# MLA weighted sums: four groups a head of 256 query columns in place of two of 512

## The chip, the cores and the metric

The kernel runs on one core of a Trainium2 chip. The metric is the device time of one launch in microseconds, the median of several runs. Times written as a point, such as 2609.62, are microseconds from the start of the profiled execution's span.

## The reference, cut to what matters

The whole program is four mixer layers (gated linear attention, dilated window attention, differential attention, MLA), each with projections and norms. The change touches MLA alone, whose core is

```python
sc = (einsum('bqhd,bkhd->bhqk', q_nope, k_nope) + einsum('bqhr,bkr->bhqk', q_pe, k_pe)) * scale
p = softmax(sc, axis=-1)                      # 8 heads, 1024 queries x 1024 keys
o = einsum('bhqk,bkhd->bqhd', p, v)           # v: 1024 keys x 128 for each head
o = o.reshape(b, s, MLA_WIDTH) * silu(z)
```

All is float32, and the result has to agree with a float32 reference.

## The kernel before, in words

To keep float32's accuracy on TensorE's single-pass float32r form, every operand is split in a high part (rounded to float32r) and a low part (what is left), and each product is three matmuls: high by high, high by low, low by high. The f32 products of other phases (without float32r) show as records of their own: each such matmul has two of them, with a weight load each.

`mla_phase` (line 2250 on) writes the program of each engine by hand, with semaphores. There are 8 heads, and for each head 8 query tiles n of 128 queries. TensorE's order in one head is that of `head` (line 2340):

- `scores(h, n)`: 10 matmuls of 512 columns into one half of the tensor `at` (lines 2332 to 2337). VectorE then takes the row maximum (L2499) and negates and scales it (L2501), ScalarE takes the exponential (L2446) with the row sum, VectorE the reciprocal (L2495), and GpSimd multiplies (L2298). The result p[n % 2] lies in the former `rope_cos` and `rope_sin` buffers, which is how the trace names it.
- `turn_p(n)`: 8 transposes of 128 x 128 (L2359), in two rounds r = 2n and 2n + 1 of four, into three PSUM banks in turn. ScalarE copies each round to `pt_hi` (L2435, named `x_hi` in the trace) and VectorE writes the remainder to `pt_lo` (L2484), which counts the semaphore `pt_evac`. `pt_hi` and `pt_lo` have room for four query tiles, so tile n takes the place of tile n - 4.
- `output(half)` (line 2362): the weighted sum for four query tiles, 512 columns. For each of 8 key tiles there are three matmuls, v_hi by pt_hi, v_hi by pt_lo and v_lo by pt_hi (L2367 to L2369), 24 in all, into the single PSUM bank `out`.
- `take_output(half)` (VectorE, L2489) multiplies the gate in `o_t` by `out` and counts `o_taken`.
- `project_q`, `project_k`, `project_v` for the next head run in the present head's end (L132 to L134).

So the order of TensorE in a head is: scores 1, the transposes of v, then for n = 2 to 7 scores n and turn_p n - 2, with output(0) between scores 6 and turn_p 4; then project_q's first half, turn_p 6, project_q's second half, project_k's first half, turn_p 7, project_k's second half, project_v's first, output(1), the next head's scores 0 and project_v's second half. The last head has no projections, so behind turn_p 5 come turn_p 6, turn_p 7 and output(1) alone.

VectorE's order in an iteration n is: reciprocal of tile n - 1, maximum of tile n, `lower_p(n - 2)`, and at n = 7 then `take_output(0)`. `take_output(1)` is the last of the head. ScalarE's order is `take_p(n - 2)`, then the exponential of tile n. At n - 2 = 0 and 4 `take_p` waits for the output group that read the buffer last (`pv_done`).

Of the kernel before, what the change touches and what calls it, by code (L numbers as in the profile page):

```python
# [27 lines left out]
P = 128  # L28
# [3 lines left out]
NT = S // P  # L32
# [2217 lines left out]
def mla_phase(nc, g):  # L2250
# [5 lines left out]
    with ExitStack() as ctx:  # L2256
# [12 lines left out]
        m = semaphores(nc, "mla_", names)  # L2269
# [37 lines left out]
        @block.tensor  # L2307
        def _(pe):
            def project(bank, u, k_tiles, first_block, halves, signal):
                for half in halves:  # L2310
                    project_half(nc, g, bank[:, cols[half]], u, half, g.lat_hi, g.lat_lo, k_tiles, first_block,
                                 signal=signal if half == halves[-1] else None)

            def project_q(u, halves=(0, 1)):
                project(q_bank, u, range(N_Q), 0, halves, m.proj_done if 1 in halves else None)

            def project_k(u, halves=(0, 1)):
                project(k_bank, u, range(N_Q, N_Q + N_KV), N_Q, halves, m.proj_done if 1 in halves else None)

            def project_v(u, halves=(1, 0)):  # L2320
                project(v_bank, u, range(N_Q, N_Q + N_KV), N_Q + N_KV, halves, g.slot_done if 0 in halves else None)

            def scores(h, n):
                if n == 0:
                    pe.wait_ge(m.lo_ready, h + 1)
                elif n >= 2:
                    pe.wait_ge(m.exps, h * NT + (n - 1))
                tile = slice(n * P, (n + 1) * P)
                for half in range(2):
                    c = cols[half]  # L2330
                    dst = at[:, (n % 2) * S:(n % 2 + 1) * S][:, c]
                    nc.tensor.matmul(dst, q_hi[:, tile], k_hi[:, c], start=True, stop=False)
                    nc.tensor.matmul(dst, q_hi[:, tile], k_lo[:, c], start=False, stop=False)
                    nc.tensor.matmul(dst, q_lo[:, tile], k_hi[:, c], start=False, stop=False)
                    q_rot = pe_both[:, h, tile]
                    nc.tensor.matmul(dst, q_rot, g.k_pe_hi[:, c], start=False, stop=False)
                    mm = nc.tensor.matmul(dst, q_rot, g.k_pe_lo[:, c], start=False, stop=True)
                mm.then_inc(m.s_done, 1)

            def head(h, last):  # L2340
                u = h % 2

                def turn_v():
                    pe.wait_ge(m.vt_copied, h + 1)
                    for t in range(NT):
                        mm = nc.tensor.transpose(v_bank[:, t * P:(t + 1) * P], v_t[:, t * P:(t + 1) * P], g.ident[:, :])
                    mm.then_inc(m.vt_done, 1)

                def turn_p(n):

                    pe.wait_ge(m.p_ready, h * NT + (n + 1))
                    for r in (2 * n, 2 * n + 1):
                        if r == 0:
                            pe.wait_ge(m.v_ready, h + 1)
                        elif r >= 3:
                            pe.wait_ge(m.pt_evac, h * R + (r - 2))
                        for t in range(4):
                            col = (4 * (r % 2) + t) * P
                            mm = nc.tensor.transpose(turn(r)[:, t * P:(t + 1) * P], p[n % 2][:, col:col + P], g.ident[:, :])  # L2359
                        mm.then_inc(m.t_done, 1)  # L2360

                def output(half):

                    pe.wait_ge(m.pt_evac, h * R + (half + 1) * (R // 2))
                    pe.wait_ge(m.o_taken, h * 2 + (half + 1))
                    for t in range(NT):
                        nc.tensor.matmul(out, v_hi[:, t, :], pt_hi[:, t, :], start=(t == 0), stop=False)  # L2367
                        nc.tensor.matmul(out, v_hi[:, t, :], pt_lo[:, t, :], start=False, stop=False)
                        mm = nc.tensor.matmul(out, v_lo[:, t, :], pt_hi[:, t, :], start=False, stop=(t == NT - 1))  # L2369
                    mm.then_inc(m.pv_done, 1)  # L2370

                scores(h, 1)
                turn_v()
                for n in range(2, NT):
                    scores(h, n)
                    if n == 6:
                        output(0)
                    turn_p(n - 2)
                if not last:
                    pe.wait_ge(g.w_ready, h + (s0 + 4))  # L2380
                    pe.wait_ge(m.exps, h * NT + (NT - 1))
                    project_q(1 - u, (0,))
                turn_p(NT - 2)
                if not last:
                    project_q(1 - u, (1,))
                    pe.wait_ge(m.exps, h * NT + NT)
                    project_k(1 - u, (0,))
                turn_p(NT - 1)
                if not last:
                    project_k(1 - u, (1,))  # L2390
                    pe.wait_ge(m.pt_evac, h * R + (R - 2))
                    project_v(1 - u, (1,))
                output(1)
                if not last:
                    scores(h + 1, 0)
                    project_v(1 - u, (0,))

            pe.wait_ge(g.w_ready, s0 + 3)
            project_q(0)
            project_k(0)  # L2400
            project_v(0, (1,))
            scores(0, 0)
            project_v(0, (0,))
            for h in range(MLA_HEADS):
                head(h, h == MLA_HEADS - 1)

        @block.scalar
        def _(act):
            for j in range(PAIRS):
                for c in range(2):  # L2410
                    hi = nc.scalar.copy(pe_both[own[c], 2 * j + c, :], q_pe[own[c], j, :])
                hi.then_inc(m.pe_hi_ready, 1)

            def take_q(h):
                act.wait_ge(m.proj_done, h * 2 + 1)
                nc.scalar.copy(q_hi, q_bank).then_inc(m.hi_ready, 1)

            def take_k(h):
                act.wait_ge(m.proj_done, h * 2 + 2)
                nc.scalar.copy(k_hi, k_bank).then_inc(m.hi_ready, 1)  # L2420

            def take_v(h):
                act.wait_ge(g.slot_done, h + (s0 + 3))
                nc.scalar.copy(v_t[:, :], v_bank).then_inc(m.vt_copied, 1)

            def head(i, u, last):
                h = i * 2 + u

                def take_p(n):

                    if n % 4 == 0:
                        act.wait_ge(m.pv_done, h * 2 + n // 4)
                    for r in (2 * n, 2 * n + 1):
                        act.wait_ge(m.t_done, h * R + (r + 1))
                        nc.scalar.copy(quarter(pt_hi, r), by_tile(turn(r))).then_inc(m.pt_high, 1)  # L2435

                for n in range(NT + 2):
                    if n >= 2:
                        take_p(n - 2)
                    elif n == 1:  # L2440
                        act.wait_ge(m.vt_done, h + 1)
                        nc.scalar.copy(v_hi[:, :, :].rearrange("p t d -> p (t d)"), v_bank).then_inc(m.vh_ready, 1)
                    if n < NT:
                        b = n % 2
                        act.wait_ge(m.nm_ready, h * NT + (n + 1))
                        nc.scalar.activation(p[b][:, :], at[:, b * S:(b + 1) * S], ACT.Exp, bias=nm[:, b:b + 1],  # L2446
                                             scale=SCALE, accum_out=den[:, b:b + 1]).then_inc(m.exps, 1)
                        if n == 0:
                            take_v(h)
                    elif n == NT and not last:  # L2450
                        take_q(h + 1)
                if not last:
                    take_k(h + 1)

            take_q(0)
            take_k(0)
            heads(act, head)

        @block.vector
        def _(dve):  # L2460
            dve.sem_inc(m.o_taken, 1)

            for j in range(PAIRS):
                dve.wait_ge(m.pe_hi_ready, j + 1)
# [12 lines left out]
            def head(i, u, last):  # L2477
# [6 lines left out]
                        nc.vector.tensor_tensor(quarter(pt_lo, r), by_tile(turn(r)), quarter(pt_hi, r), ALU.subtract).then_inc(m.pt_evac, 1)  # L2484

                def take_output(half):
                    dve.wait_ge(m.pv_done, h * 2 + (half + 1))
                    o = g.o_t[:, bass.ds(h, 1), cols[half]].rearrange("p o s -> p (o s)")
                    nc.vector.tensor_tensor(o, o, out, ALU.mult).then_inc(m.o_taken, 1)  # L2489

# [224 lines left out]
```

## Time and profile before

| | |
|---|---|
| median of 3 runs | 2930.48 us (2926.63 to 2930.64) |
| profiled execution, its own time | 2925.82 us |
| its span | 2924.0 us |
| TensorE busy | 2763.1 us, 94% of the span |
| VectorE, ScalarE, GpSimd busy | 53%, 41%, 35% |
| mean granted TensorE clock | 0.979 |

The MLA phase runs from about 2431.8 (first scores) to 2812.1 (last take_output). A busy TensorE in this profile is not TensorE at its peak: a 512-column matmul's record lasts 0.39 us, while the next one starts 0.23 us later. The distance from start to start (the pitch) is what a matmul costs in a stream.

### The profile page before, as it was taken

The numbers are of one execution on the slowest core, as the hardware profiler recorded it, in microseconds if no ns is written. First come the engines' busy times: TensorE is split into PE (matmuls) and PEld (weight loads), VectorE is DVE, ScalarE is ACT, GpSimd is POOL, SyncE is SP. The second block draws the span as 40 slices with busy tenths as digits, with TensorE's granted clock in tenths as the row PEclk, the third lists the DMA queues.
The fourth block names the chain that finished last, engine by engine and source line by source line (L and its number), as shares of the span: only waits on it lengthen the run. The fifth ranks groups of instructions, "written<-read, shape, count | busy, mean of one in ns | idle before, by whom it ended". The sixth has DMA issues, their size and how long they took to land. (4 is left out here: it accounts for less than half of the span.)

```text
span 2924.0 us, 37625 instructions
## 1 busy us (share of the span) xinstructions
PE 2763.1 (94%) x14062; PEld 2250.0 (77%) x14062; DVE 1544.5 (53%) x2036; ACT 1187.8 (41%) x2026; POOL 1023.9 (35%) x554
## 2 busy tenths in 40 slices
PE   7999999999999999979799999999889998999988
PEld 6887787778888888867477777777667787888866
DVE  6765665704444154556455656665634325556553
ACT  4133222424444244433445555555623424444432
POOL 4453453164444543331242323333031342323240
PEclk9999999999999999989899999999999999999989
DMA  4223423111000110021111111111032110000021
GB/s 168 86 79 122 129 72 129 65 58 37 29 29 30 45 36 29 29 102 65 60 44 33 41 30 44 37 44 37 15 108 80 43 44 22 15 8 15 8 94 58
DMA packets 57303, 162.28 MB, mean 56 GB/s; under 512 B 8400, under 2 KB 10064, under 8 KB 57168
## 3 DMA queue, kind: packets, MB, share of 16 engines
q1 hardware_dynamic: 49968, 134.17, 14.1%
q10 hardware_dynamic: 7200, 26.22, 2.8%
q8 instruction: 96, 1.57, 0.2%
q14 instruction: 39, 0.32, 0.0%
HBM read 133.99 MB, written 17.99 MB: 52 GB/s over the span
## 5 line engine op out<-in xcount | busy, mean ns | idle before, releaser
L108 POOL TENSOR_SCALAR w_hi<-w_raw 128x1024 fp32r<-128x1024 f32 x126 | 137.9, 1094 | 1087.2 <-PE pj L1750 372.4
L110 POOL TENSOR_TENSOR w_lo<-w_raw,w_hi 128x1024 fp32r<-128x1024 f32 x126 | 312.1, 2477 | 19.3 <-issue 4.1
L1300 PE MATMUL pj<-x_hi,w_hi 128*128 128x512 f32 x672 | 279.0, 415 | 4.0 <-POOL w_lo L110 4.0
L1302 PE MATMUL pj<-x_hi,w_lo 128*128 128x512 f32 x672 | 263.2, 392 | 0.0
L1301 PE MATMUL pj<-x_lo,w_hi 128*128 128x512 f32 x672 | 263.1, 391 | 0.0
L132 PE MATMUL pj<-x_hi,w_hi 128*128 128x512 f32 x544 | 218.6, 402 | 3.3 <-DVE gate_cumsum L576 3.0
L1748 PE MATMUL pj<-x_hi,w_hi 128*128 128x512 f32 x480 | 211.7, 441 | 9.1 <-POOL w_lo L110 9.1
L134 PE MATMUL pj<-x_hi,w_lo 128*128 128x512 f32 x544 | 212.7, 391 | 0.0
L133 PE MATMUL pj<-x_lo,w_hi 128*128 128x512 f32 x544 | 212.4, 390 | 0.0
L1993 DVE TENSOR_REDUCE da_neg_max<-at 128x1 f32<-128x1024 f32 x128 | 150.6, 1217 | 82.2 <-PE at L1776 82.0
L1750 PE MATMUL pj<-x_hi,w_lo 128*128 128x512 f32 x480 | 191.0, 398 | 0.0
L1749 PE MATMUL pj<-x_lo,w_hi 128*128 128x512 f32 x480 | 190.1, 396 | 0.0
L824 PE MATMUL pj<-x_hi,out_w_hi 128*128 128x512 f32 x384 | 152.2, 396 | 0.6 <-DVE o_t L984 0.6
L1300 PEld LDWEIGHTS pj<-x_hi,w_hi 128*128 128x128 f32 x672 | 127.6, 190 | 29.5 <-POOL w_lo L110 4.5
L825 PE MATMUL pj<-x_lo,out_w_hi 128*128 128x512 f32 x384 | 150.1, 391 | 0.0
L826 PE MATMUL pj<-x_hi,out_w_lo 128*128 128x512 f32 x384 | 149.9, 390 | 0.0
L1302 PEld LDWEIGHTS pj<-x_hi,w_lo 128*128 128x128 f32 x672 | 126.6, 188 | 27.7
L1301 PEld LDWEIGHTS pj<-x_lo,w_hi 128*128 128x128 f32 x672 | 126.8, 189 | 24.0
L1897 ACT COPY da_p_t<-pj 128x512 f32<-128x512 f32 x128 | 75.0, 586 | 170.3 <-PE pj L1784 166.2
L1534 DVE TENSOR_TENSOR swa_q<-pj,swa_cos 128x512 f32<-128x512 f32 x60 | 41.1, 689 | 192.0 <-PE pj L1302 191.4
L1468 ACT ACTIVATE swa_p<-swa_p,swa_neg_max 128x256 f32<-128x256 f32 (+1 forms) x192 | 89.0, 464 | 120.4 <-DVE swa_neg_max L1569 120.4
L906 ACT ACTIVATE out_squares<-o_t 128x512 f32<-128x512 f32 x64 | 40.4, 633 | 234.4 <-DVE o_t L993 114.1
(377 smaller groups left out, 6842.5 us busy)
## 6 DMA issues: line engine op xcount, KB each, us to landing
w_raw<-w_slots SPq DMA_DIRECT2D x158, 512.0 KB, 3.5
o_t<-ada_t ACTq DMA_DIRECT2D x24, 512.0 KB, 3.5
ada_row<-ada_t ACTq DMA_DIRECT2D x24, 512.0 KB, 3.5
x_res<-o_t SPq DMA_DIRECT2D x24, 512.0 KB, 2.8
o_t<-x_res SPq DMA_DIRECT2D x24, 512.0 KB, 6.4
da_swapped<-da_raw SPq DMA_DIRECT2D x64, 128.0 KB, 2.3
o_t<-x_t SPq DMA_DIRECT2D x4, 1024.0 KB, 9.1
o_t<-x_t SPq DMA_DIRECT2D x8, 512.0 KB, 5.5
```

Of the source, the lines that this page charges most:

```text
L110: nc.gpsimd.tensor_tensor(g.w_lo[:, u, :], g.w_raw[:, u, :], g.w_hi[:, u, :], ALU.subtract)\
L132: nc.tensor.matmul(dst, w_hi, x_hi[:, k, cols], start=(j == 0), stop=False)
L133: nc.tensor.matmul(dst, w_hi, x_lo[:, k, cols], start=False, stop=False)
L134: mm = nc.tensor.matmul(dst, w_lo, x_hi[:, k, cols], start=False, stop=(j == n - 1))
L824: nc.tensor.matmul(dst, w_hi[:, w], g.x_hi[:, k, cols[half]], start=(k == 0), stop=False)
L1300: nc.tensor.matmul(proj(half), g.w_hi[:, u, w], g.x_hi[:, k, cols[half]], start=(k == 0), stop=False)
L1301: nc.tensor.matmul(proj(half), g.w_hi[:, u, w], g.x_lo[:, k, cols[half]], start=False, stop=False)
L1302: mm = nc.tensor.matmul(proj(half), g.w_lo[:, u, w], g.x_hi[:, k, cols[half]], start=False, stop=(k == KT - 1))
L1748: nc.tensor.matmul(proj(half), g.w_hi[:, u, w], g.x_hi[:, k, cols[half]], start=(k == 0), stop=False)
L1749: nc.tensor.matmul(proj(half), g.w_hi[:, u, w], g.x_lo[:, k, cols[half]], start=False, stop=False)
L1750: mm = nc.tensor.matmul(proj(half), g.w_lo[:, u, w], g.x_hi[:, k, cols[half]], start=False, stop=(k == KT - 1))
L1993: nc.vector.tensor_reduce(nm[:, col:col + 1], map_banks(c), AX.X, ALU.max, negate=True).then_inc(m.nm_ready, 1)
```

## The change

Each `output` handles two query tiles (256 columns) in place of four (512), so a head has four groups of 24 matmuls, each half as wide. Group j waits for `pt_evac` of its own two tiles. Groups 0 and 2 wait for the bank `out` to be taken; groups 1 and 3 write the other half of the same bank. The groups stand behind scores 4, behind scores 6, behind project_q's first half (ahead of turn_p 6), and at the place of the former output(1). ScalarE's `take_p` waits at every even tile for the group that read its slot last, and `take_output` waits for two groups.

```diff
-                def output(half):
-
-                    pe.wait_ge(m.pt_evac, h * R + (half + 1) * (R // 2))
-                    pe.wait_ge(m.o_taken, h * 2 + (half + 1))
+                def output(j):
+
+                    pe.wait_ge(m.pt_evac, h * R + 4 * (j + 1))
+                    if j % 2 == 0:
+                        pe.wait_ge(m.o_taken, h * 2 + (j // 2 + 1))
+                    pair = slice(j % 2 * 2 * P, (j % 2 + 1) * 2 * P)
                     for t in range(NT):
-                        nc.tensor.matmul(out, v_hi[:, t, :], pt_hi[:, t, :], start=(t == 0), stop=False)
-                        nc.tensor.matmul(out, v_hi[:, t, :], pt_lo[:, t, :], start=False, stop=False)
-                        mm = nc.tensor.matmul(out, v_lo[:, t, :], pt_hi[:, t, :], start=False, stop=(t == NT - 1))
+                        nc.tensor.matmul(out[:, pair], v_hi[:, t, :], pt_hi[:, t, pair], start=(t == 0), stop=False)
+                        nc.tensor.matmul(out[:, pair], v_hi[:, t, :], pt_lo[:, t, pair], start=False, stop=False)
+                        mm = nc.tensor.matmul(out[:, pair], v_lo[:, t, :], pt_hi[:, t, pair], start=False, stop=(t == NT - 1))
                     mm.then_inc(m.pv_done, 1)
...
-                    if n == 6:
-                        output(0)
+                    if n in (4, 6):
+                        output(n // 2 - 2)
                     turn_p(n - 2)
                 if not last:
                     pe.wait_ge(g.w_ready, h + (s0 + 4))
                     pe.wait_ge(m.exps, h * NT + (NT - 1))
                     project_q(1 - u, (0,))
+                output(2)
                 turn_p(NT - 2)
...
-                output(1)
+                output(3)
...
-                    if n % 4 == 0:
-                        act.wait_ge(m.pv_done, h * 2 + n // 4)
+                    if n % 2 == 0:
+                        act.wait_ge(m.pv_done, h * 4 + n // 2)
...
             dve.sem_inc(m.o_taken, 1)
+            dve.sem_inc(m.pv_done, 1)
...
-                    dve.wait_ge(m.pv_done, h * 2 + (half + 1))
+                    dve.wait_ge(m.pv_done, h * 4 + (2 * half + 3))
```

## Rows read from the trace of the kernel before

**Rows 1.** The page's part 1: busy time, share of the span, instructions.
```profile
PE 2763.1 (94%) x14062; PEld 2250.0 (77%) x14062; DVE 1544.5 (53%) x2036; ACT 1187.8 (41%) x2026; POOL 1023.9 (35%) x554
```
**Rows 2.** Windows: stretch and length, busy us of PE, PEld, DVE, ACT, POOL, PE clock.
```profile
2480.00:2765.00 285.00, 283.68 (x1457) 236.10 (x1456) 162.94 (x270) 130.95 (x216) 74.43 (x60) 1.00 0.04 12
2796.00:2812.00 16.00, 11.54 (x49) 8.69 (x47) 6.39 (x11) 4.39 (x8) 2.24 (x2) 0.79 0.00 0
```
**Rows 3.** Line L2475, once a head (ns min/median/max, first and last start): heads 2 and 8.
```profile
L2475 DVE TENSOR_TENSOR x_hi<-at,x_hi x1: 1225/1225/1225, 2475.4 to 2475.4; 128x1024 fp32r<-128x1024 f32 x1
...
L2475 DVE TENSOR_TENSOR x_hi<-at,x_hi x1: 1224/1224/1224, 2759.5 to 2759.5; 128x1024 fp32r<-128x1024 f32 x1
```
**Rows 4.** Timeline (start us, us, engine, line): output(0) of a middle head, turn_p 4.
```profile
2598.04 0.40 PE L2367 MATMUL pj<-x_hi,mla_v_hi 128*128 128x512 f32 x1
...
2600.10 0.19 PEld L2368 LDWEIGHTS pj<-mla_p_t_lo,mla_v_hi 128*128 128x128 f32 x1
...
2603.50 1.03 PE L2359 MATMUL pj<-ident,rope_cos 128*128 128x128 f32 x8
```
**Rows 5.** Timeline: f32 products of other phases with 128, 256 and 64 columns.
```profile
1506.47 1.98 PEld L1794 LDWEIGHTS pj<-da_p_t,da_v 128*128 128x128 f32 x16
1506.69 1.95 PE L1794 MATMUL pj<-da_p_t,da_v 128*128 128x128 f32 x16
...
1508.40 0.48 PE L1748 MATMUL pj<-x_hi,w_hi 128*128 128x512 f32 x1
...
674.84 1.02 PE L1364 MATMUL at<-swa_k,swa_q 128*128 128x256 f32 x4
...
738.74 3.29 PE L1391 MATMUL at<-swa_p_t,swa_v 128*128 128x64 f32 x28
...
741.86 0.44 PE L1361 MATMUL at<-swa_k,swa_q 128*128 128x128 f32 x2
```
**Rows 6.** Timeline: project_q's first half, lower_p 5, take_output(0), turn_p 6.
```profile
2607.47 0.48 PE L132 MATMUL at<-mla_latents_hi,w_hi 128*128 128x512 f32 x1
...
2608.29 1.29 DVE L2484 TENSOR_TENSOR mla_p_t_lo<-pj,x_hi 128x512 fp32r<-128x512 f32 x2
...
2609.50 0.68 DVE L2489 TENSOR_TENSOR o_t<-o_t,pj 128x512 f32 x1
2609.62 1.03 PE L2359 MATMUL pj<-ident,rope_cos 128*128 128x128 f32 x8
```
**Rows 7.** Timeline: lower_p 1 and the last matmul of scores 4.
```profile
2590.15 1.29 DVE L2484 TENSOR_TENSOR mla_p_t_lo<-pj,x_hi 128x512 fp32r<-128x512 f32 x2
...
2591.46 0.40 PE L2337 MATMUL at<-mla_k_pe_lo,x_lo 128*128 128x512 f32 x1
```
**Rows 8.** Timeline: the end of a middle head (k copied, k lowered, output(1) begins).
```profile
2616.39 1.02 ACT L2420 CAST x_hi<-at 128x1024 fp32r<-128x1024 f32 x1 [0.75 <-PE at L134]
...
2617.44 1.22 DVE L2475 TENSOR_TENSOR x_hi<-at,x_hi 128x1024 fp32r<-128x1024 f32 x1 [0.97 <-ACT x_hi L2420]
2617.55 0.39 PE L2367 MATMUL pj<-x_hi,mla_v_hi 128*128 128x512 f32 x1
```
**Rows 9.** Timeline: the last head from turn_p 5 to take_output(1).
```profile
2796.04 1.03 PE L2359 MATMUL pj<-ident,rope_sin 128*128 128x128 f32 x8
...
2798.80 0.68 DVE L2489 TENSOR_TENSOR o_t<-o_t,pj 128x512 f32<-128x512 f32 x1
...
2800.82 1.97 PE L2359 MATMUL pj<-ident,rope_sin 128*128 128x128 f32 x8 [1.82 <-POOL rope_sin L2298]
...
2803.44 0.69 DVE L2484 TENSOR_TENSOR mla_p_t_lo<-pj,x_hi 128x512 fp32r<-128x512 f32 x1 [0.16 <-ACT x_hi L2435]
2804.19 0.79 PE L2367 MATMUL pj<-x_hi,mla_v_hi 128*128 128x512 f32 x1 [1.40 <-DVE mla_p_t_lo L2484]
...
2811.42 0.69 DVE L2489 TENSOR_TENSOR o_t<-o_t,pj 128x512 f32<-128x512 f32 x1 [7.29 <-PE pj L2369]
```

## The prediction

> **What bounds the kernel now.** I read four views in this order. The page's busy times come first: TensorE is busy 94% of the span, no other engine more than 53% [rows 1]. That figure is an average over all phases, so I went to the windows of the MLA phase. Over 285 us of its middle heads TensorE is busy 283.68 us at a granted clock of 1.00; VectorE has 163 us of work there and ScalarE 131 us [rows 2]. The reader should see a phase in which nothing but TensorE's own queue of work counts. Next I wanted the period of one head: the operation L2475, issued once a head, starts at 2475.4 and six heads later at 2759.5, so a head takes 284.1 / 6 = 47.35 us [rows 3]. Last, the timeline, for the cost of a single matmul and for the order of the four engines around each place that the change touches. From the first matmul of output(0) to the first transpose behind it are 2603.50 - 2598.04 = 5.46 us for 24 matmuls of 512 columns, 0.2275 us each; within a stream the starts lie 0.2267 apart, and I use that [rows 4]. 512 columns at the 2.4 GHz level are 0.2133 us, so a float32r matmul carries some 0.013 us beyond its columns.
>
> With TensorE without gaps, moving work earlier inside a middle head can give nothing. Only TensorE's own total, new waits of TensorE, and the last head, where it does idle, count.
>
> **The change part by part.**
>
> *The matmuls.* Removed are 8 heads x 48 = 384 matmuls of 512 columns, 384 x 0.2267 = 87.1 us. Added are 768 of 256 columns with 768 weight loads. No float32r matmul of 256 columns is in the trace, so its pitch has to be bounded. The columns alone take 256 / 2.4 GHz = 0.1067 us. Nearest rows: the f32 records stream their columns twice (those of L1364, 256 columns, lie about (1.02 - 0.39) / 3 = 0.21 us apart, twice 0.107), so the stream L1794 of 128 columns has 256 columns' worth behind each weight load [rows 5]. It takes 1508.40 - 1506.69 = 1.71 us for 16, and the matmul behind it lasts 0.48 in place of 0.39 since its weights come late; with that 0.09 it is 1.80 / 16 = 0.1125 us [rows 5]. The stream L1391 has half the columns and takes (741.86 - 738.74) / 28 = 0.111 us, hardly less: that is the floor a weight load sets [rows 5]. The load's record there and in the MLA output is the same 0.19 us [rows 4]. So two quantities meet at about 0.11 us. The float32r extra of 0.013 us on top of 0.1067 gives 0.120 us if it belongs to the matmul, 0.113 if it grows with the columns. I take 0.120, since nothing in the rows ties that extra to the columns: L1364's records, with the same 512 columns' worth as a wide float32r matmul, do without it at 0.21 [rows 5]. Then 768 x 0.120 = 92.2 us: **+5.1 us**. Ends kept for the range: 0.107 gives 82.2 (-4.9 us), 0.1125 gives 86.4 (-0.7), and a load that is not hidden until its record ends, 0.19, gives 145.9 (+58.8).
>
> The Trainium skill, page TensorE: Matmul & The Clock Gate, section Back-to-back issue gap, puts a warm matmul at N / 2.4 + 2.5 ns, which is 0.109 us for 256 columns and 0.216 for 512. By it the sum of this part would be 768 x 0.109 - 384 x 0.216, an estimate of +1 us, and the trace's 0.2267 at 512 does not agree with it. The same page's section on LDWEIGHTS puts the load of 128 columns at 107 ns, which is all of a 256-column matmul and half of a 512-column one: a rule that speaks against this change. No row here shows a float32r pair at that width.
>
> *The edges of groups.* A stream of short matmuls leaves the next instruction's weights less ahead: the 0.09 us behind L1794 [rows 5]. With 32 groups it lies between 0 and 2.9 us. At a pitch of 0.120 the load has time to spare, so I take 0.
>
> *The group behind scores 4.* output(0) waits for lower_p 1. That ends at 2590.15 + 1.29 = 2591.44, and the group's first weights would be loaded at 2591.46 with the last matmul of scores 4 [rows 7]. It fits by a hair; nil, at most 0.1 us a head. Queued behind a wait here would be all of TensorE. The pair behind scores 6 stands where output(0) stood, at the same distance from lower_p 3, which was no wait before: nil. The exponentials of later tiles come later by the moved 2.7 us and TensorE comes later with them.
>
> *The group behind project_q, middle heads.* This is the new wait. output(2) starts a bank, so it needs `o_taken` of take_output(0), and that stands on VectorE behind lower_p 5. lower_p 5 ends at 2608.29 + 1.29 = 2609.58, take_output(0) at 2609.50 + 0.68 = 2610.18 [rows 6]. Both follow from turn_p 5, whose distance to this place is unchanged. TensorE is free for the next work at 2609.62, where turn_p 6 now starts without a wait [rows 6]. A release reaches TensorE 0.06 us after the VectorE operation's end (2803.44 + 0.69 to 2804.19 [rows 9]), and the first matmul then still has its weight load in front, the 0.09 by which 0.48 exceeds 0.39 [rows 6]. So the group starts at 2610.33, 0.71 us late, and turn_p 6 and all behind it with it. Seven heads: **+5.0 us**. From turn_p 6 on the distances are as before.
>
> *The end of a middle head.* output(3) is 2.6 to 2.9 us in place of 5.4. It hides the path of k to the next head's scores: ScalarE until 2617.41, VectorE until 2618.66 [rows 8]. The group begins at 2617.55 and ends about 2620.4, so 1.7 us of cover is left: nil. Were it gone, each us of lateness would cost 7. take_p 0 of the next head waits for output(2), long done, and take_p 2 for output(3), long done.
>
> *The last head.* No projection separates turn_p 5 and the group. TensorE is free at 2796.04 + 0.88 = 2796.92; take_output(0) ends at 2799.48, so output(2) begins at 2799.54 [rows 9]. At the full clock it takes 2.9 us, to 2802.5. turn_p 6 and 7 follow; their last round waits for a bank to be copied and lowered (0.59 + 0.69 us beyond the transposes and their latency, about 2.0), and output(3) waits for the same chain of that last round: 4.1 us together, so 2806.6. 2.9 us of matmuls and 0.2 of latency end at 2809.7, against 2811.42 now [rows 9]: -1.7. But the wait of 2.6 us is longer than the 1.82 behind which turn_p 7 now runs at the lower clock level (8 transposes in 1.97 us for 1.03; 16 us at a mean clock of 0.79 are 16 x 0.21 / 0.5 = 6.7 us at half) [rows 2, 9]. If output(2) begins at half clock it ends some 1.7 us later: 0. If output(3) too is at half, +2.2. I take the middle, **0**.
>
> **The sum** is +5.1 + 5.0 + 0 = +10.1 us: 2925.8 + 10.1 = 2935.9 for the profiled execution. That execution is 4.7 us below the median of the three runs, of which two are at 2930.5; the time asked for is a median, so 2930.5 + 10.1 = 2940.6. A measurement of this kernel can tell about 0.2%, 5.9 us, from no change.
>
> **The rivals.**
>
> *The extra grows with the columns* (0.113 us, half of a wide matmul). For it: L1794 at 0.1125 with the same stream per load. Against it: L1794 is not float32r. Matmuls -0.7, wait +5.0, last head 0: 2935.
>
> *The extra vanishes, faster than before.* A 256-column matmul writes half a bank and could run at its bare column time, 0.107 us, -4.9 us at lines L2367 to L2369 of all heads; with the last head's 1.7 back the sum is 5.0 - 4.9 - 1.7 = -1.6: 2929. It decides from a pitch below 0.109. For it: matmul starts within L1794 lie 1.71 / 16 = 0.107 apart. Against it: the load's floor of 0.111. The gap rule of the Trainium skill (page TensorE: Matmul & The Clock Gate, section Back-to-back issue gap) would put the pitch near here.
>
> *The weight load is no longer hidden.* Its record is 0.19 us, and with 0.107 us of columns to cover it the pitch could be 0.19: +58.8 + 5.0 = 2994. Against it: L1794 has the same 0.19 loads at a pitch of 0.1125.
>
> *More waits than one.* The edges cost 2.9, output(0) is late in each head by 0.1, and the last head is at half clock: 5.1 + 5.0 + 2.9 + 0.8 + 2.2 = +16.0, 2946.5.
>
> That the change does not do what it says I give no chance: widths, places and counts stand in the diff.
>
> **How the numbers follow.** Chances: forecast 0.50, more waits 0.12, extra by columns 0.20, bare columns 0.12, load not hidden 0.06. The low end of the range is between bare columns (2929) and extra by columns (2935), at 2930; the high end is more waits with some 5 us for a run's own spread, 2951. That leaves out the unhidden load and half of the bare columns. Slower by over 0.2%: nearly all of the forecast, all of more waits and of the unhidden load, less what a run's spread takes back, 0.62. Within 0.2%: extra by columns, most of bare columns and the rest, 0.32. Faster by over 0.2%: 0.06, bare columns with luck in the last head and in the spread.
>
> **What would show it.** In the profile of the changed kernel the matmuls of L2373 or thereabouts should be 768 of 128x256 at a pitch of 0.120 (0.107, 0.113 and 0.19 are the rivals). L2475 should recur every 47.35 + 0.64 + 0.71 = 48.7 us. TensorE should stand idle in each middle head before output(2) with VectorE's take_output as the releaser. The last take_output should start about 10 us later than 2811.42. I am wrong if the head's period is under 48 us, or if an idle gap is named elsewhere.

## The result, and the profile after

The changed kernel takes 2934.81 us (median of ten runs, 2931.78 to 2938.52), the kernel before 2927.83 us (median of ten, 2926.59 to 2930.64). The ratio is 1.0024, with a 95% interval of 1.0015 to 1.0033: slower by 7 us, and by 4.4 to 9.7 us with the interval. The profiled execution of the changed kernel took 2935.43 us with a span of 2933.6 us and a mean clock of 0.978.

The page's busy times and the window over the same 285 us of middle heads answer to [rows 1, 2]:

```profile
PE 2771.8 (94%) x14446; PEld 2274.2 (78%) x14446; DVE 1544.7 (53%) x2036; ACT 1187.2 (40%) x2026; POOL 1024.8 (35%) x554
```
```profile
2480.00:2765.00 285.00, 280.41 (x1696) 244.13 (x1695) 160.68 (x267) 127.79 (x213) 74.63 (x60) 1.00 0.04 12
```

TensorE has 384 matmuls more, and in the middle heads it is busy 280.4 us of 285 where it was 283.7. It is still the engine that sets the time, but it now waits. The 3.3 us less are the six idle times of 0.55 us that are read below.

The operation that recurs once a head (L2479 now; engine and form, then ns and the first and last start), heads 2 and 8, answers to [rows 3]:

```profile
L2479 DVE TENSOR_TENSOR x_hi<-at,x_hi x1: 1225/1225/1225, 2482.3 to 2482.3; 128x1024 fp32r<-128x1024 f32 x1
...
L2479 DVE TENSOR_TENSOR x_hi<-at,x_hi x1: 1224/1224/1224, 2774.4 to 2774.4; 128x1024 fp32r<-128x1024 f32 x1
```

(2774.4 - 2482.3) / 6 = 48.68 us a head, against 47.35. The 1.33 us are in two places of the timeline. The first is the group of 24 matmuls behind scores 4 (start us, us, engine, line), which answers to [rows 4]:

```profile
2607.99 0.28 PE L2369 MATMUL pj<-x_hi,mla_v_hi 128*128 128x256 f32 x1
2608.10 0.28 PE L2370 MATMUL pj<-mla_p_t_lo,mla_v_hi 128*128 128x256 f32 x1
...
2610.86 1.03 PE L2359 MATMUL pj<-ident,rope_cos 128*128 128x128 f32 x8
```

From the first to the transposes behind it are 2.87 us, 0.1196 us for each. Two matmuls of 256 columns cost 0.2392 where one of 512 costs 0.2267.

The second is output(2) of the same head, with VectorE's lower_p 5 and take_output(0), which answers to [rows 6]:

```profile
2615.65 1.29 DVE L2488 TENSOR_TENSOR mla_p_t_lo<-pj,x_hi 128x512 fp32r<-128x512 f32 x2
...
2616.85 0.68 DVE L2493 TENSOR_TENSOR o_t<-o_t,pj 128x512 f32 x1
...
2617.67 0.35 PE L2369 MATMUL pj<-x_hi,mla_v_hi 128*128 128x256 f32 x1 [0.55 <-DVE o_t L2493]
...
2620.61 1.04 PE L2359 MATMUL pj<-ident,rope_cos 128*128 128x128 f32 x8
```

The profile names take_output as the releaser. The idle time that it prints is 0.55 us, counted from the end of the last matmul's record, which holds latency that a stream hides. Without the wait the first matmul would have started one pitch behind the projection's last (2616.73 + 0.23 = 2616.96), so the wait costs 0.71 us plus the 0.07 us by which this first record is longer than 0.28.

The source view of L2369 says how often a record of that line came after an idle time (us, times). The second row is this wait, once in each of the eight heads: 7 x 0.55 us and 2.55 us in the last. The first row counts weight loads too: nine of its ten entries (11.0 us) are the weight-load queue's, and TensorE's matmuls waited for lower_p once, for 1.4 us in the last head.

```profile
its engine sat idle before it (us, times) until:
  DVE mla_p_t_lo L2488: 12.4, 10
  DVE o_t L2493: 6.4, 8
```

The last head, from scores 7's tile to the end, answers to [rows 9]:

```profile
2808.72 1.04 PE L2359 MATMUL pj<-ident,rope_sin 128*128 128x128 f32 x8
...
2811.48 0.68 DVE L2493 TENSOR_TENSOR o_t<-o_t,pj 128x512 f32<-128x512 f32 x1
...
2812.31 0.35 PE L2369 MATMUL pj<-x_hi,mla_v_hi 128*128 128x256 f32 x1 [2.55 <-DVE o_t L2493]
2815.25 1.04 PE L2359 MATMUL pj<-ident,rope_cos 128*128 128x128 f32 x8
...
2819.36 0.38 PE L2369 MATMUL pj<-x_hi,mla_v_hi 128*128 128x256 f32 x1 [1.40 <-DVE mla_p_t_lo L2488]
...
2822.53 0.69 DVE L2493 TENSOR_TENSOR o_t<-o_t,pj 128x512 f32<-128x512 f32 x1 [3.23 <-PE pj L2371]
```

output(2) takes 2.94 us there, output(3) 3.17 us to take_output: both at the full clock, in spite of 2.55 us of idle time ahead of the first.

**The sum by the trace.** Whole runs of one kernel differ by several us, and part of that lies ahead of MLA: its first scores start at 2431.8 in the profile of before and at 2434.4 in that of the changed kernel, though nothing ahead of them was changed. So I compare the MLA stretch, from the first scores (L2332) to the start of the last take_output. Before it is 2811.42 - 2431.77 = 379.65 us, after 2822.53 - 2434.45 = 388.08 us: +8.4. What follows it to the end of the span is 112.6 us before and 111.1 after. These are the starts in the changed kernel:

```profile
L2332 PE MATMUL at<-x_hi x128: 389/395/792, 2434.4 to 2807.6; 128*128 128x512 f32 x128
```

### The profile page after: what moved, and what is told of

Its sections match the earlier page's. It is cut to its first block and busy times, and to the rows that moved or that the text cites. A ratio compares the mean times of both kernels' runs of the same rounds, so it can differ in the third digit from the quotient of the medians.

```text
span 2933.6 us, 38422 instructions
## 1 busy us (share of the span) xinstructions
PE 2771.8 (94%) x14446; PEld 2274.2 (78%) x14446; DVE 1544.7 (53%) x2036; ACT 1187.2 (40%) x2026; POOL 1024.8 (35%) x554
## 5 line engine op out<-in xcount | busy, mean ns | idle before, releaser
L1794 PEld LDWEIGHTS pj<-da_p_t,da_v 128*128 128x128 f32 x1024 | 128.3, 198 | 14.1 <-ACT da_p_t L1897 9.2
```

## The experiments

Theory: the added time is 4.8 us of width (768 x 0.1196 - 384 x 0.2267) and seven waits of 0.73 us for take_output(0), with a small gain in the last head. Rivals: the width is free and all is waits and edges; or the added time is all width; or the last head decides by its clock. All results in one table, the experiments below it. "Head" is the period of L2475 or its like over six heads; "MLA" is the stretch defined above. The ratios are to runs of the kernel before that were taken beside each kernel, and their medians are the ones in the first row.

| kernel | head | MLA | median of its runs | ratio to before, 95% |
|---|---|---|---|---|
| before | 47.35 | 379.6 | 2927.33, 2927.83, 2928.36; 2931.17 (one run, beside the two last rows) | |
| changed | 48.68 | 388.1 | 2934.81 | 1.0024, 1.0015 to 1.0033 |
| take_output(0) earlier | 48.07 | 382.8 | 2928.91 | 1.0009, 1.0000 to 1.0018 |
| width alone | 47.98 | 384.8 | 2933.64 | 1.0026, 1.0015 to 1.0038 |
| four of 128 columns | 57.93 | 471.8 | 3017.87 (one run) | |
| output(2) behind turn_p 6 | 47.93 | 381.1 | 2930.03 | 1.0006, 0.9996 to 1.0017 |
| slower take_output(0) | 49.28 | 394.0 | 2938.18 | 1.0046, 1.0032 to 1.0059 |
| last head alone | 47.35 | 379.9 | 2927.83 | 1.0000, 0.9991 to 1.0009 |
| last alone, behind turn_p 6 | 47.35 | 377.1 | 2924.12 | 0.9988, 0.9978 to 0.9998 |
| that, take earlier | 47.35 | 376.6 | 2923.45 | 0.9984, 0.9975 to 0.9993 |
| last head wide | 48.68 | 389.0 | 2935.50 (one run) | |
| changed, once more | 48.68 | 387.9 | 2938.21 (one run) | |

**Take_output(0) moved forward.**

```diff
                     elif n >= 2:
+                        if n == 6:
+                            take_output(0)
                         lower_p(n - 2)
-                    if n == 7:
-                        take_output(0)
-                    elif n == NT and not last:
+                    if n == NT and not last:
```

> The changed kernel with take_output(0) moved on VectorE from behind lower_p 5 to ahead of lower_p 4. Theory (half of the added time is the wait of output(2) for take_output(0)): take_output(0) then fits into VectorE's idle 2.5 us ahead of lower_p 4, the wait of about 0.73 us a head shrinks to the wait for lower_p 5, 0.1 to 0.15 us; the head's period falls from 48.68 to about 48.1 us, and the whole comes out 4 to 5 us faster than the changed kernel. Rival (the added time in the middle heads is all width and edges of the groups): the period stays at 48.7 and the time with it.

The period fell by 0.61 us and the MLA stretch by 5.3 us. The ratio to before fell from 1.0024 to 1.0009, which is 4.4 us. The timeline of this kernel shows where take_output(0) went and what is left, here for a middle head and then for the last one:

```profile
2609.50 1.04 PE L2359 MATMUL pj<-ident,rope_cos 128*128 128x128 f32 x8
...
2609.82 0.69 DVE L2493 TENSOR_TENSOR o_t<-o_t,pj 128x512 f32 x1 [1.54 <-PE pj L2371]
2610.76 1.29 DVE L2488 TENSOR_TENSOR mla_p_t_lo<-pj,x_hi 128x512 fp32r<-128x512 f32 x2 [0.25 <-ACT x_hi L2438]
...
2807.82 0.38 PE L2369 MATMUL pj<-x_hi,mla_v_hi 128*128 128x256 f32 x1 [1.87 <-DVE mla_p_t_lo L2488]
```

take_output(0) now lies in time that VectorE had to spend waiting for ScalarE anyway, and the releaser of the last head's output(2) is lower_p 5 (L2488). The period is still 0.09 us above that of width alone, what is left of the wait. The rival that put all the middle heads' loss on width falls.

**Width alone.** In the kernel before, each matmul of `output` as two halves, no other edit:

```diff
-                    for t in range(NT):
-                        nc.tensor.matmul(out, v_hi[:, t, :], pt_hi[:, t, :], start=(t == 0), stop=False)
...
+                    for q in range(HALF // 256):
+                        c = slice(q * 256, (q + 1) * 256)
+                        for t in range(NT):
+                            nc.tensor.matmul(out[:, c], v_hi[:, t, :], pt_hi[:, t, c], start=(t == 0), stop=False)
...
```

> The kernel before, its two groups a head where they were, with each matmul of 512 columns issued as two of 256 (no new place and no new wait). Theory (0.1196 us a matmul of 256 columns): 768 x 0.1196 - 384 x 0.2267 = +4.8 us over before, a head's period of 47.35 + 0.6 = 47.95 us, last head as slow as before. Rival (width costs nothing, waits and edges do it all): the period stays at 47.35.

The starts of L2477 (its form of L2475) in that kernel:

```profile
L2477 DVE TENSOR_TENSOR x_hi<-at,x_hi x1: 1225/1225/1225, 2474.8 to 2474.8; 128x1024 fp32r<-128x1024 f32 x1
...
L2477 DVE TENSOR_TENSOR x_hi<-at,x_hi x1: 1225/1225/1225, 2762.7 to 2762.7; 128x1024 fp32r<-128x1024 f32 x1
```

287.9 / 6 = 47.98, +0.63 a head where 0.60 was expected; the stretch is 5.2 us longer. The width is not free, and its price is the pitch times the count. The whole runs alone would not have shown that it is only a part of the loss: their ratio, 1.0026 (1.0015 to 1.0038), is as high as the changed kernel's. Runs of one kernel differ by several us, part of it outside MLA, so the split into width and wait rests on the period and the stretch.

**Four of 128 columns.** The same edit with 128 in place of 256.

> The kernel before with each of its 512-column matmuls of the weighted sums issued as four of 128 columns, no other edit. If a float32r matmul's pitch is the larger of its columns (0.053 us here) and the floor of the weight load (0.111 us in the f32 rows), the 1536 matmuls cost 170.5 us in place of 87.1: MLA 379.6 + 83 = 463 us. If the 0.013 us of a float32r matmul comes on top of that floor, the pitch is 0.12 to 0.125: MLA 477 to 485 us. If the 0.013 us was a property of the columns, pitch 0.111 again. A pitch well above 0.125 would mean that short float32r matmuls lose their single pass.

One run: 3017.87 us. The stretch is 2903.5 - 2431.7 = 471.8 us, +92.2, which fits neither sum as it stands. The timeline says why. The pitch itself is the floor's, as in the rows of a middle head here,

```profile
2456.04 0.28 PE L2371 MATMUL pj<-x_hi,mla_v_lo 128*128 128x128 f32 x1
2456.15 0.27 PE L2369 MATMUL pj<-x_hi,mla_v_hi 128*128 128x128 f32 x1
...
2460.51 0.27 PE L2369 MATMUL pj<-x_hi,mla_v_hi 128*128 128x128 f32 x1
```

39 matmuls in 4.36 us, 0.112 each, which makes 1536 x 0.112 - 87.1 = +85 us. The other 7 us or so are the clock of the last head. Windows of that kernel (the third number from the end is the granted clock):

```profile
2882.00:2890.00 8.00, 7.32 (x35) 7.32 (x35) 0.62 (x2) 0.00 (x0) 0.00 (x0) 0.52 0.01 2
2890.00:2903.40 13.40, 13.40 (x63) 13.23 (x63) 0.00 (x0) 0.00 (x0) 0.00 (x0) 0.50 0.00 0
```

The last group's 96 matmuls take 20.8 us at half clock where 10.8 would do at full, 10.0 us more. The kernel before loses 1.6 us there too, and 0.9 in turn_p 7, which ran at the full clock here (1.09 us against 1.97 [rows 9]); 10.0 - 1.6 - 0.9 = 7.5. With 512, 256 and 128 columns the pitches at full clock are 0.2267, 0.1196 and 0.112 us: 0.013 above the columns' own time for the first two, and the floor of the 64-column f32 stream, 0.111 [rows 5], for the third. So the 0.013 us do not grow with the columns, and they do not come on top of that floor. That the floor is the weight load is the prediction's reading; no kernel here leaves loads out.

**output(2) behind turn_p 6.**

```diff
-                output(2)
                 turn_p(NT - 2)
+                output(2)
```

> The changed kernel with output(2) behind turn_p 6 in place of ahead of it. Theory (wait for take_output(0)): turn_p 6 takes the 0.88 us in which TensorE stood idle, so the wait goes; period 47.95 us, and in the last head turn_p 6 also runs in an idle time, about 1 us more: 6 us faster than the changed kernel, within 2 us of before. Rival (no wait at work): the period stays at 48.7 us.

The period is 47.93, the stretch 381.1: 7.0 us less than the changed kernel. In the timeline turn_p 6 starts while take_output(0) runs, and no wait is left in the middle heads:

```profile
2615.11 0.68 DVE L2493 TENSOR_TENSOR o_t<-o_t,pj 128x512 f32 x1
2615.22 1.04 PE L2359 MATMUL pj<-ident,rope_cos 128*128 128x128 f32 x8
```

**A slower take_output(0).**

```diff
                     dve.wait_ge(m.pv_done, h * 4 + (2 * half + 3))
+                    if half == 0:
+                        nc.vector.tensor_reduce(mx[:, 2:3], out, AX.X, ALU.max)
```

> The changed kernel with a second VectorE pass over the bank (a maximum into a spare column, some 0.6 to 0.7 us, the result unused) ahead of take_output(0) in each head. Theory (wait for take_output(0)): each head's output(2) starts later by the whole of that operation, period 48.68 + 0.65 = 49.3 us, the whole 5 us slower than the changed kernel. Rival (VectorE has slack there, since it is busy 53%): no change.

The period rose by 0.60 us, and in the middle heads output(2) is released by the same operation, later:

```profile
2614.24 0.68 DVE L2495 TENSOR_TENSOR o_t<-o_t,pj 128x512 f32 x1
2615.06 0.35 PE L2369 MATMUL pj<-x_hi,mla_v_hi 128*128 128x256 f32 x1 [1.15 <-DVE o_t L2495]
```

Lengthening, shortening and sidestepping the wait move the period by +0.60, -0.61 and -0.75 us. The stretch grew by 5.9 us: 4.2 of it in seven heads, the rest in the last, where output(2) waited 3.15 us and then took 2816.62 - 2812.18 = 4.4 us, at half clock for a part.

**The last head alone.** Seven heads keep their two wide groups, the last has the four narrow ones. `output_wide` is the former `output`, counting `pv_done` by two:

```diff
-                    if n in (4, 6):
+                    if last and n in (4, 6):
                         output(n // 2 - 2)
+                    elif n == 6:
+                        output_wide(0)
...
-                output(2)
+                if last:
+                    output(2)
...
-                output(3)
+                output(3) if last else output_wide(1)
```

> Four groups of 256 columns in the last head alone, at the changed kernel's places; the seven others keep two groups of 512. Theory (the change gains in the last head's idle time and loses in the others by width and wait): the head's period is before's 47.35 us, and the stretch from the first scores to the last take_output is 379.6 - 1.5 to 2 = about 378 us. Rival (the last head's 1.8 us in the changed kernel's trace is a matter of the clock in that execution): 379.6 or more.

The rival was right here: 379.9 us and a ratio of 1.0000. After the same idle time as in the changed kernel the clock fell. Windows of this kernel, the idle time and output(2), and then the same two of the changed kernel:

```profile
2797.00:2799.60 2.60, 0.09 (x1) 0.00 (x0) 2.49 (x6) 1.95 (x4) 0.16 (x1) 1.00 0.00 0
2799.60:2804.10 4.50, 4.46 (x25) 4.49 (x26) 0.00 (x0) 0.00 (x0) 1.13 (x1) 0.62 0.00 0
```
```profile
2809.60:2812.30 2.70, 0.15 (x2) 0.02 (x1) 2.56 (x6) 2.01 (x4) 0.25 (x1) 1.00 0.00 0
2812.30:2815.30 3.00, 2.99 (x25) 3.00 (x26) 0.00 (x0) 0.00 (x0) 1.12 (x1) 1.00 0.02 5
```

4.50 us for 24 matmuls at a clock of 0.62, against 2.94 at 1.00. That is 1.5 us, as much as the changed kernel's last head gained: from turn_p 5's start to the last take_output it took 2822.53 - 2808.72 = 13.81 us, where the kernel before took 2811.42 - 2796.04 = 15.38 [rows 9].

**The same with output(2) behind turn_p 6.**

> As the kernel with four groups in the last head alone, and output(2) there behind turn_p 6. Theory: turn_p 6 runs in the idle time before take_output(0) ends, so the last head ends another 1 us or so earlier, about 377 us from the first scores to the last take_output; the whole 2 to 4 us faster than before. Rival: the group's late start lets the clock fall again and gives it back.

**And with take_output(0) ahead of lower_p 4.**

> As the last, with take_output(0) on VectorE ahead of lower_p 4 in every head. Theory: output(2) of the last head starts 0.6 us earlier, bound now by lower_p 5; the end of the head is set by turn_p 7 (bound by GpSimd's normalization of tile 7), so the whole gains 0 to 0.6 us over the last, and the middle heads keep 47.35 us.

377.1 and 376.6 us, ratios 0.9988 (0.9978 to 0.9998) and 0.9984 (0.9975 to 0.9993). The idle times in front of the last head's output(2) are short in these, and the clock stays at full through the head; in the first of the two:

```profile
2803.28 0.36 PE L2369 MATMUL pj<-x_hi,mla_v_hi 128*128 128x256 f32 x1 [0.63 <-DVE o_t L2506]
```

By the ratios they are 3.5 and 4.7 us ahead of the kernel before (0.6 to 6.4 and 2.0 to 7.3 us with the intervals), and 10 to 12 us ahead of the changed one; between the two, 0.7 us of medians decides nothing.

**The last head wide, and the changed kernel once more.**

> The changed kernel with the last head's two groups of 512 columns at their old places. Theory: seven heads carry the width and the wait, 7 x 1.33 = 9.3 us over before's 379.6 from the first scores to the last take_output, so 388.9, and the last head runs as before, with the clock at half over turn_p 7 and the start of the last group. Rival (the added cost sits elsewhere than in the seven heads): another sum.

> The changed kernel once more, for the last head alone. output(2) there follows 2.55 us of idle TensorE: in the first profile it ran at the full clock (2.94 us), in the kernel with four groups in the last head alone at half for most of its length (4.45 us). If the fall of the clock is not bound to this kernel's order but varies between executions, the second profile may show either; the stretch from the first scores to the last take_output is 388.1 us with the full clock and 389 to 390 with the half one. Rival (the order decides): 388.1 again.

389.0 us with the last head wide, where 388.9 was expected. The changed kernel's second profile has its last output(2) at the full clock again (2.94 us) and 387.9 us. So in two profiles of two the changed kernel kept its clock there, and the kernel with the four groups in the last head alone lost it in its one. Whether the order or chance decides stays open: the idle times are 2.55, 2.56 and 2.56 us, the same.

## Why the prediction was right

Right were the direction, both middle-head terms and the range. By its own steps:

- *The matmuls.* 0.120 us taken, 0.1196 measured: +4.8 us where +5.1 stood. The choice of the fixed extra over the one that grows with the columns is confirmed by the pitches at 512 and 256 columns. The Trainium skill, page TensorE: Matmul & The Clock Gate, section Back-to-back issue gap, gives N / 2.4 + 2.5 ns for an isolated matmul, 0.109 us here; the trace does not agree with it for float32r, where the extra is 13 ns.
- *The edges.* 0 taken. The width alone gives 47.98 - 47.35 = 0.63 a head against 0.60 by the pitch; edges are 0.03 us at most in a head with two groups.
- *The group behind scores 4.* No wait was forecast. In the changed kernel's trace it starts at 2607.99 without an idle time, with lower_p 1 done at 2607.74 (2606.45 + 1.29).
- *The wait of output(2).* 0.71 us a head forecast; the period leaves 1.33 - 0.60 = 0.73, or 0.70 by the 0.63 of width alone. Three experiments moved it.
- *The end of a middle head.* Nil forecast, and no idle time is there.
- *The last head.* This is the term that was mis-sized. 0 was taken, as the middle of a full-clock branch (-1.7) and half-clock ones (0 to +2.2). The stretch says 8.4 - 4.8 - 7 x 0.73 = -1.5, and the last head read by itself 13.81 - 15.38 = -1.57: the full-clock branch, in both profiles. The forecast priced that branch well, but did not say which would come. With four groups in the last head alone the same idle time was followed by the half clock; whether the full clock here was luck or the order's doing is not shown.
- *Behind MLA* nothing was forecast. The rest of the span is 111.1 us in both profiles of the changed kernel, 112.6 before. The granted clock over 13 us of the out phase's first matmuls is 0.83 (2827 to 2840) where it was 0.68 (2816 to 2829). The rest is 111.1 us with the slower take_output(0) too, and between 112.4 and 114.6 us in the other kernels, without an edit there; what sets it was not tried, so this 1.5 us was not shown to be the change's.

+10.1 was forecast and +7.0 measured; the last head and the rest are 3.0 us by the profiles, though the medians' interval of 4.4 to 9.7 us is too wide to confirm such a split. The sign "last take_output about 10 us later" came true at 2822.5 - 2811.4 = 11.1 us, but 2.7 of these lie ahead of MLA, where nothing was changed; that match is luck. The absolute 2940.6 was a further 2.7 us too high since the median of the first three runs, 2930.48, came out at 2927.83 over ten.

The rivals: the time alone would have chosen the wrong one. The measured 2934.8 is what the extra by columns gave, 2935, and lies further from the forecast's 2940.6. It is the pitch, 0.1196, that rules out bare columns (0.107), the extra by columns (0.113) and the unhidden load (0.19), and of the "more waits than one" none was found. The extra by columns was also mis-added: half of a wide matmul, twice as often, costs +0.0 and not -0.7 us, which belongs to 0.1125.

## What to carry to other kernels

In a stretch where the bound engine has no gaps, work moved earlier gains nothing, and cutting it into smaller pieces costs each piece's fixed part; gains lie only where the engine idles, here the last of eight heads. These runs show it for a stretch in which TensorE had 283.7 us of work in 285. Before a group is placed ahead of another, look at what the first needs from the other engines: a group that needs an operation standing behind a later one in its engine's queue waits for both, and 0.7 us in front of the bound engine is paid in every pass. Apply such a change to the pass that has the gap and leave the others, and look at the order there too: in the last head alone the four groups lost nothing and gained nothing (379.9 us), and only with output(2) behind turn_p 6 did they gain some 4 us where the changed kernel lost 7.

## What the runs showed of the hardware

- The pitch of float32r matmuls with a weight load each is 0.2267, 0.1196 and 0.112 us for 512, 256 and 128 columns at the full clock. 128 columns cost nearly as much as 256.
- At half clock the extra of 0.013 us is gone: the pitch is 0.426 us for 512 columns (kernel before), 0.213 for 256 (width alone) and 0.213 for 128 (four of 128), in the last group of each. 256 columns at 1.2 GHz are 0.2133 us. A split in two would cost nothing there, by an estimate from these pitches, and 128 columns are no cheaper than 256.

```profile
2804.78 0.63 PE L2368 MATMUL pj<-mla_p_t_lo,mla_v_hi 128*128 128x512 f32 x1
...
2806.91 0.60 PE L2367 MATMUL pj<-x_hi,mla_v_hi 128*128 128x512 f32 x1
```
```profile
2807.96 0.41 PE L2371 MATMUL pj<-x_hi,mla_v_lo 128*128 128x256 f32 x1
...
2813.08 0.33 PE L2371 MATMUL pj<-x_hi,mla_v_lo 128*128 128x256 f32 x1
```
```profile
2883.16 0.41 PE L2371 MATMUL pj<-x_hi,mla_v_lo 128*128 128x128 f32 x1
...
2903.00 0.41 PE L2371 MATMUL pj<-x_hi,mla_v_lo 128*128 128x128 f32 x1
```

They are 5, 24 and 93 matmuls apart: 2.13 / 5, 5.12 / 24 and 19.84 / 93.

- An idle time of 2.55 us left the clock at full in two profiles and was followed by half clock in another with the same idle time; 3.15 us were followed by half clock in the one profile that had it.
- At half clock the stream of 128-column matmuls in the last head ran 20.8 us, over which the granted clock was 0.50 to 0.52, without the clock coming back, though TensorE was never without work. The kernel before, with 512 columns at the same place, was back at full within 3.2 us: its group starts at 2804.19 [rows 9], and this record is the first with almost its full-clock length,

```profile
2807.34 0.41 PE L2368 MATMUL pj<-mla_p_t_lo,mla_v_hi 128*128 128x512 f32 x1
```

and with 256 columns (width alone) the group took 2815.95 - 2807.36 = 8.6 us for 48 matmuls that need 5.7 at full, so the clock came back on its way. What makes the difference was not tried by itself.
